# Sample keys and values copied to bf16 in DRAM, value blocks beside the first norm, eight staging tiles, residual input by quarters

**Profile.** One profiled execution on the slowest core, in us unless ns is written; L12 is line 12 of the kernel. 1 busy time (PEld: TensorE's weight loads), 2 busy tenths in 40 slices (PEclk: granted clock), 3 DMA queues, 4 the chain that ended last, 5 costly groups with the idle time before them and its releaser, 6 DMA issues.

```text
span 2174.6 us, 35623 instructions; the slowest of 8 cores (2153.2 to 2174.6 us)
## 1 busy us (share of the span) xinstructions
PE 1907.0 (88%) x12972; PEld 972.2 (45%) x12972; DVE 1052.9 (48%) x2308; ACT 718.7 (33%) x1635; POOL 188.4 (9%) x255
## 2 busy tenths in 40 slices
PE   4999556699988986669989999999999999999891
PEld 1445334346553454445434444444444444444440
DVE  7946687423355034435874333433333333333588
ACT  2111887222135453331354344023112203302235
POOL 2000432001010011110000000000000000000000
PEclk9999667699998997769989999999999999999996
DMA  9354200398991579997034433354244253245503
GB/s 161 65 87 86 43 1 2 74 239 148 172 166 39 98 112 170 167 170 124 1 59 80 78 62 60 58 100 79 34 91 73 50 107 66 54 68 99 102 20 145
DMA packets 72233, 196.11 MB, mean 90 GB/s; under 512 B 18672, under 2 KB 25840, under 8 KB 71424
## 3 DMA queue, kind: packets, MB, share of 16 engines
q0 software_dynamic: 44912, 165.70, 44.8%
q1 hardware_dynamic: 27152, 28.14, 4.4%
HBM read 343.84 MB, written 15.47 MB: 165 GB/s over the span
## 4 chain that ended last, share of the span: by engine, by line
PE 72%; DMA 11%; DVE 9%; issue 4%; ACT 3%; POOL 0%; DVEq 0%; ACTq 0%; SPq 0%; POOLq 0%
PE psb L1562 29%; PE psb L1190 14%; PE psb L1813 10%; DMA ws<-kTs 8%; PE psb L438 4%; DVE RT L114 3%; PE psb L1831 3%; DMA WIN<-w_in_s 2%; PE psb L1126 2%; PE psb L1210 1%; PE psb L1223 1%; ACT D L128 1%; PE psb L503 1%; PE psb L504 1%; DVE LNT L114 1%
## 5 line engine op out<-in xcount | busy, mean ns | idle before, releaser
L1562 PE MATMUL psb<-AT,ws 128*128 128x512 bf16 (+1 forms) x4224 | 667.5, 319 | 11.4 <-ACT AT L128 6.1
L1562 PEld LDWEIGHTS psb<-AT,ws 128*128 128x128 bf16 x4224 | 322.1, 98 | 357.3 <-issue 25.0
L1813 PE MATMUL psb<-ACTG,ws 128*128 128x512 bf16 (+1 forms) x1536 | 240.5, 317 | 2.7 <-DMA ws<-w_down 2.0
L133 ACT ACTIVATE GE<-psb 128x512 f32<-128x512 f32 x88 | 47.9, 594 | 466.3 <-PE psb L1562 466.3
L1813 PEld LDWEIGHTS psb<-ACTG,ws 128*128 128x128 bf16 x1536 | 115.9, 98 | 126.7 <-issue 4.9
L114 DVE TENSOR_TENSOR RT<-RT,psb 128x512 f32<-128x512 f32 (+1 forms) x192 | 92.1, 528 | 129.7 <-PE psb L1813 110.6
L124 DVE SCALAR_TENSOR_TENSOR RT<-RT,psb 128x512 f32<-128x512 f32 (+1 forms) x144 | 69.6, 529 | 174.7 <-PE psb L1190 136.4
L124 DVE SCALAR_TENSOR_TENSOR CA<-GE,CW,CA 128x975 f32<-128x975 f32 (+3 forms) x176 | 125.9, 757 | 55.2 <-ACT CA L128 50.3
L134 DVE COPY GS<-psb 128x64 f32<-128x64 f32 x44 | 9.9, 225 | 273.2 <-ACT GE L128 273.2
L1730 DVE TENSOR_REDUCE SM<-psb 4x1 f32<-4x256 f32 (+2 forms) x100 | 41.5, 416 | 201.3 <-PE psb L1689 200.7
L1190 PE MATMUL psb<-AT,ws 128*128 128x512 bf16 (+1 forms) x768 | 127.1, 322 | 12.1 <-ACT AT L128 11.8
(11 more groups left out here) (236 smaller groups left out, 2486.1 us busy)
## 6 DMA issues: line engine op xcount, KB each, us to landing
ws<-w_gate POOLq DMA_DIRECT2D x22, 1024.0 KB, 8.8
ws<-w_up POOLq DMA_DIRECT2D x22, 1024.0 KB, 8.0
ws<-kTs POOLq DMA_DIRECT2D x16, 1024.0 KB, 34.8
ws<-vs POOLq DMA_DIRECT2D x16, 1024.0 KB, 40.6
ws<-w_down POOLq DMA_DIRECT2D x32, 512.0 KB, 6.3
RT<-xr SPq DMA_DIRECT2D x4, 2180.0 KB, 33.6
ws<-w_out POOLq DMA_DIRECT2D x8, 1024.0 KB, 15.8
ws<-w_k POOLq DMA_DIRECT2D x8, 1024.0 KB, 11.4
```

The lines of the kernel that those rows point to most:

```text
L133: return en.e.activation(out=out, in_=in_, func=AF.Copy)
L1562: ins = pe.e.matmul(ps[:, 0:c1 - c0], W[:, kc, mm * 128:(mm + 1) * 128], self.AT[:, kc, c0:c1], start=(kc == 0), stop=(kc == KC - 1))
L1813: ins = pe.e.matmul(banks[b][:, 0:c1 - c0], W[:, fl, (mo % 2) * 128:(mo % 2 + 1) * 128], self.ACTG[gi % 2][:, fl, c0:c1], start=(fl == 0), ...
```

**Starting point.**

| | before |
|---|---|
| time, median of 3 runs | 2269.52 us (2175.46 to 2354.65) |
| profiled execution, its own time | 2176.9 us |
| span of its slowest core (core 2) | 2174.6 us |
| spans of the eight cores | 2153.2 to 2174.6 us |
| busy share of TensorE, VectorE, ScalarE, GpSimd | 88%, 48%, 33%, 9% |
| share of the chain that ended last: PE, DMA, DVE | 72%, 11%, 9% |
| read from and written to HBM by the core | 343.84 MB, 15.47 MB |
| DMA, mean over the span | 90 GB/s |

**Computes.**

```python
u = x @ w_in
a_out, new_pool = pool_mixer(u[..., :D_POOL], pool_buf, pos0, w_pool, pool_scale)
b_out, new_re, new_im = ssm_mixer(u[..., D_POOL:], ...)      # ends in z * sigmoid(z @ w_glu + b_glu)
mix = concatenate([a_out, b_out], axis=-1) @ w_out
h = layer_norm(ALPHA * x + mix, ln1_g, ln1_b)
# mk, mv: mem @ w_k, mem @ w_v for prompts (also outputs); the cache, per sample, for samples
h = layer_norm(ALPHA * h + cross_attn(h, mk, mv, w_q, w_o), ln2_g, ln2_b)
f, new_conv = conv_ffn(h, conv_buf, w_gate, w_up, conv_w, conv_b, w_down)
y = layer_norm(ALPHA * h + f, ln3_g, ln3_b)
```

**Modification.**

- A new internal DRAM tensor `kvb` of 22 blocks: samples 5 to 15 have their keys and values copied to it, f32 to bf16, DRAM to DRAM. GpSimd issues 4 copies during the input projection and 18 between its `spread` steps of the state-space mixer. Attention then loads these eleven samples from `kvb`; samples 0 to 4 are loaded from f32 as before.
- Value blocks 3 to 7 are queued behind the first norm's sums (before: only block 7), and fewer lie between the blocks of the output projection. ScalarE's evictions follow, six of them between the norm's casts.
- Eight staging tiles in place of four.
- The residual's input (8.7 MB) is loaded in quarters, the first once the first block of `w_out` has landed, the others after key blocks 1, 3 and 7 have been evicted.
- The gate's bias is loaded at the start. In attention VectorE's wait for its reciprocal goes by another counter. In the FFN the second norm's scaling steps come two to a chunk in chunks 2 to 9, and waits for two state outputs are taken from VectorE and ScalarE. Some semaphores have other names.

```diff
@@ -36,6 +36,7 @@
 ORD2 = (tuple(range(16)), tuple(range(8, 16)) + tuple(range(8)))
 ORD3 = (tuple(range(16)), tuple(range(16)))
 SB_BASE = 16640
+KVB0 = 5
 TWO_PI_LO = 6.283185
 MAGIC = 12582912.0
 K1 = 144
@@ -208,6 +209,7 @@
         self.w_o = self.din("w_o", [8, 128, KC, 256])
         self.kTs_d = self.din("kTs", [16, 128, KC, NMEM])
         self.vs_d = self.din("vs", [16, 128, 2, D])
+        self.kvb = nc.dram_tensor("kvb", [22, 128, KC * NMEM], BF16, kind="Internal").ap()
         self.w_gate = self.din("w_gate", [22, 128, KC, 256])
         self.w_up = self.din("w_up", [22, 128, KC, 256])
         self.w_down = self.din("w_down", [4, 8, 128, 8, 256])
@@ -325,7 +327,7 @@
         self.KT = self.sb("KT", [128, KC, NMEM], BF16, OFF_XT)
         self.VV = self.sb("VV", [128, 2, D], BF16, OFF_XT + 8192)
         self.MT = self.sb("MT", [128, KC, NMEM], BF16, OFF_BT + 23040)
-        self.STG = [self.sb("STG%d" % i, [128, 256], F32, OFF_BT + 31232 + 1024 * i) for i in range(4)]
+        self.STG = [self.sb("STG%d" % i, [128, 256], F32, OFF_BT + (31232 if i < 4 else 13568) + 1024 * i) for i in range(8)]
         lo = OFF_A2 + lnt
         self.PB = [self.sb("PB%d" % i, [128, 2, 256], BF16, lo + 1024 * i) for i in range(4)]
         self.SM = [self.sb("SM%d" % i, [128, 8], F32, lo + 4096 + 32 * i) for i in range(4)]
@@ -604,6 +606,8 @@
         pool.wait_ge("up", 1)
         for g in range(4):
             pool.e.dma_start(out=self.WP[g], in_=self.w_pool[g], max_dma_last_dim=8192).then_inc(*pool.dma("win%d" % g, "wp"))
+        pool.wait_ge("up", 4)
+        self.pool_kvb(pool, 0, 4)
 
     def pe_w_pool(self, pe):
         for g in range(4):
@@ -1095,14 +1100,15 @@
         pool.wait_ge("coef", 2)
         pool.wait_ge("cst", 0)
         pool.wait_ge("pt", 7)
-        pool.wait_ge("spool0", 6)
-        pool.wait_ge("spool1", 7)
+        pool.wait_ge("row2", 6)
+        pool.wait_ge("row3", 7)
         self.pool_spread(pool, 0)
         pool.wait_ge("wp", 7)
         for b in range(4):
             pool.e.dma_start(out=self.WG[b], in_=self.w_glu[b], max_dma_last_dim=8192).then_inc(*pool.dma("win%d" % b, "wg"))
         for q in range(1, 8):
             self.pool_spread(pool, q)
+            self.pool_kvb(pool, 4 + (q - 1) * 18 // 6, 4 + min(q, 6) * 18 // 6)
 
     def sp_mix(self, sp):
         sp.wait_ge("fs", 7)
@@ -1149,13 +1156,13 @@
         sp.wait_ge("pssm", 0)
         sp.wait_ge("sssm", 0)
         sp.wait_ge("ztr", (7, 1))
-        sp.e.dma_start(out=self.BG, in_=self.bglu_d).then_inc(*sp.dma("bglu", 0))
-
-
-
-    RING = ([(t, j) for i in range(8) for t, j in (("wo", i), ("wk", i), ("wv", i - 2)) if j >= 0] + [("wv", 6), ("wv", 7)]
-            + [("wq", i) for i in range(8)])
-    KV = [n for i in range(8) for n in (2 * i, 2 * i + 1, 12 + 2 * i, 13 + 2 * i) if i >= 2 or n < 4] + [28, 29, 30, 31]
+
+
+
+    RING = ([("wo", 0), ("wk", 0), ("wo", 1), ("wk", 1), ("wo", 2), ("wk", 2), ("wo", 3), ("wk", 3), ("wo", 4), ("wk", 4), ("wv", 0),
+             ("wo", 5), ("wk", 5), ("wo", 6), ("wk", 6), ("wv", 1), ("wo", 7), ("wk", 7)]
+            + [("wv", i) for i in range(2, 8)] + [("wq", i) for i in range(8)])
+    KV = list(range(10)) + [16, 17] + list(range(10, 14)) + [18, 19, 14, 15] + list(range(20, 32))
 
     def ring(self, tag, i):
         return (self.RING.index((tag, i)) + 2) % 4
@@ -1224,23 +1231,31 @@
                                   start=(kc == 0), stop=(kc == KC - 1))
             ins.then_inc(*pe.sig("kv", n))
 
+    def stg(self, k):
+        return "stg%d" % (k % 8) if k % 8 < 4 else "row%d" % (k % 4)
+
     def act_kv(self, en, n):
         en.wait_ge("kv", n)
         dst = self.KT[:, n, :] if n < 16 else self.VV[:, n % 2, ((n - 16) // 2) * 256:((n - 16) // 2 + 1) * 256]
         copy(en, dst, self.bank_of["kv", n][:, 0:256])
         k = self.KV.index(n)
-        if k >= 4:
-            en.wait_ge("stg%d" % (k % 4), k - 4)
-        copy(en, self.STG[k % 4], self.bank_of["kv", n][:, 0:256]).then_inc(*en.sig("kvA", n))
+        if k >= 8:
+            en.wait_ge(self.stg(k), ("stg", k - 8))
+        copy(en, self.STG[k % 8], self.bank_of["kv", n][:, 0:256]).then_inc(*en.sig("kvA", n))
+
+    def sp_residual(self, sp, q):
+        sp.e.dma_start(out=self.RT[:, 4 * q:4 * q + 4, :], in_=self.xr[:, 4 * q:4 * q + 4, :]).then_inc(*sp.dma("prm%d" % (4 + q), "xr"))
 
     def sp_kv(self, sp):
         for k, n in enumerate(self.KV):
             sp.wait_ge("kvA", n)
+            if n in (1, 3, 7):
+                self.sp_residual(sp, {1: 1, 3: 2, 7: 3}[n])
             if n < 16:
                 dst = self.p_mem_k[n]
             else:
                 dst = self.p_mem_v[n % 2, :, ((n - 16) // 2) * 256:((n - 16) // 2 + 1) * 256]
-            sp.e.dma_start(out=dst, in_=self.STG[k % 4]).then_inc(*sp.dma("stg%d" % (k % 4), k))
+            sp.e.dma_start(out=dst, in_=self.STG[k % 8]).then_inc(*sp.dma(self.stg(k), ("stg", k)))
 
 
 
@@ -1577,11 +1592,12 @@
         for i in range(8):
             self.pe_ring_chunks(pe, "wo", i, self.ABT, "res")
             self.pe_keys(pe, i)
-            if i >= 2:
-                self.pe_values(pe, i - 2)
-        self.pe_values(pe, 6)
+            if i in (4, 6):
+                self.pe_values(pe, i // 2 - 2)
+        self.pe_values(pe, 2)
         self.pe_ln(pe, "1")
-        self.pe_values(pe, 7)
+        for i in range(3, 8):
+            self.pe_values(pe, i)
         need = lambda kc, b: ("lna", ("1", kc, b))
         for i in range(4):
             self.pe_ring_chunks(pe, "wq", i, self.AT, "qT", (0,), need)
@@ -1606,18 +1622,24 @@
                 self.act_square(en, "1", "wo", mo)
             self.act_kv(en, 2 * i)
             self.act_kv(en, 2 * i + 1)
-            if i >= 2:
-                self.act_kv(en, 12 + 2 * i)
-                self.act_kv(en, 13 + 2 * i)
-        self.act_kv(en, 28)
-        self.act_kv(en, 29)
+            if i in (4, 6):
+                self.act_kv(en, 12 + i)
+                self.act_kv(en, 13 + i)
+        self.act_kv(en, 20)
+        self.act_kv(en, 21)
         self.act_ln_stats(en, "1")
-        self.act_kv(en, 30)
-        self.act_kv(en, 31)
+        self.act_kv(en, 22)
+        self.act_kv(en, 23)
+        self.act_kv(en, 24)
+        self.act_kv(en, 25)
         en.wait_ge("gb1", 0)
         en.wait_ge("gc1", 0)
         for kc in range(KC):
             self.act_ln_cast(en, "1", kc, 0)
+            if kc in (3, 7, 10):
+                n = {3: 26, 7: 28, 10: 30}[kc]
+                self.act_kv(en, n)
+                self.act_kv(en, n + 1)
         for n in range(8):
             self.act_ln_cast(en, "1", 2 * n, 1)
             self.act_ln_cast(en, "1", 2 * n + 1, 1)
@@ -1734,7 +1756,7 @@
                 n = its[j][0]
                 dve.wait_ge("smx", j)
                 S_ = self.SM[j % 4]
-                dve.e.reciprocal(out=S_[0:n, 3:4], in_=S_[0:n, 2:3]).then_inc(*dve.sig("rcp", j))
+                dve.e.reciprocal(out=S_[0:n, 3:4], in_=S_[0:n, 2:3]).then_inc(*dve.tick())
             if i >= 2:
                 j = i - 2
                 n = its[j][0]
@@ -1765,10 +1787,22 @@
                 en.wait_ge("o", j)
                 copy(en, self.item_o(its[j]), self.bank_of["o", j].rearrange("p (d k) -> p d k", d=4)[:, :, 0:n]).then_inc(*en.sig("ot", j))
 
+    def pool_kvb(self, pool, n0, n1):
+
+        for n in range(n0, n1):
+            q = KVB0 + n // 2
+            src = self.vs_d[q].rearrange("p t d -> p (t d)") if n % 2 else self.kTs_d[q].rearrange("p k m -> p (k m)")
+            pool.e.dma_start(out=self.kvb[n], in_=src, max_dma_last_dim=8192).then_inc(*pool.dma("kvb", n))
+
     def pool_loads_smp(self, pool):
         for q in range(16):
-            self.wload(pool, self.kv_slot(2 * q), ("kq", q), self.kTs_d[q], KC, NMEM, self.kv_free(2 * q))
-            self.wload(pool, self.kv_slot(2 * q + 1), ("vq", q), self.vs_d[q], 2, D, self.kv_free(2 * q + 1))
+            n = 2 * (q - KVB0)
+            if n == 0:
+                pool.wait_ge("kvb", 21)
+            k = self.kTs_d[q] if n < 0 else self.kvb[n].rearrange("p (k m) -> p k m", k=KC)
+            v = self.vs_d[q] if n < 0 else self.kvb[n + 1].rearrange("p (t d) -> p t d", t=2)
+            self.wload(pool, self.kv_slot(2 * q), ("kq", q), k, KC, NMEM, self.kv_free(2 * q))
+            self.wload(pool, self.kv_slot(2 * q + 1), ("vq", q), v, 2, D, self.kv_free(2 * q + 1))
 
     def pool_loads_o(self, pool):
         for i in range(8):
@@ -1923,16 +1957,15 @@
             self.dve_down(dve, gi)
             for f in range(8 * gi + 16, min(8 * gi + 24, FC)):
                 self.dve_ffn_chunk(dve, f)
-        dve.wait_ge("scv", 0)
-        dve.wait_ge("pcv", 0)
 
     def act_ffn(self, en):
         en.wait_ge("cw", 0)
         en.wait_ge("fl", 0)
         for f in range(FC):
             self.act_ffn_chunk(en, f)
-            if f < KC:
-                self.act_ln_scale(en, "2", f)
+            if 2 <= f < 10:
```

(48 more changed lines are left out.)

**Predicted.** DMA queues set the pace in sample attention. From 2177 us, minus 60 (attention), 14 (value blocks) and 2 (staging), plus 5 (ScalarE copies), gives about 2106; predicted 2108 us, range 2070 to 2165.

**Effect.** Change in run time: -3.0%.

The changed kernel takes 2107.7 us (median of 4 executions, 2107.2 to 2108.9); its ratio to the kernel before is 0.9695, with a 95% interval of 0.9672 to 0.9718. On these terms the kernel before takes 2173.0 and 2175.5 us, so the change saves some 66 us. Stages are read on core 2, which in the kernel before was the slowest; in the changed kernel core 4 is, with a span of 2106.0 us.

What follows compares the result with a forecast made beforehand.

Steps and rivals of the forecast that it cites:

- Attention, forecast 60 us less: Sample attention: eleven of sixteen samples read as bf16, half the source bytes, so the stage ends at 915 us against 976.
- its rivals: Attention loads: elements bound them, bf16 staying 13 us a sample (within slower case, 0.07); or placement, f32 copies near 134 us.
- 41 us until the last eleven samples: Attention: time allowed from the stage's start at 782 us before the eleven bf16 samples begin.
- 8.4 us for each of these: Attention: TensorE's six items per bf16 sample, about 1.4 us each, outlasting the expected 6.5 us load.
- The clock, called an upside: Attention: some upside if the clock rises; a key matmul's minimum is 270 ns, its median 378.
- I count them as free: The 22 copies' 136 us of DMA, mostly in 217 to 435 us at DMA share 0.11 to 0.17, cost nothing.
- Copies at 6.2 us a block: Each of 22 copies to bf16 takes about 6.2 us, at the casting loads' rate of 167 to 170 GB/s.
- Value blocks, forecast 14 us: First norm: four more value blocks of 3.5 us each fill 14 us of PE's time without work.
- without work for about 25 us: First norm, 631 to 660 us less one block: PE has no work for about 25 us.
- Eight staging tiles, forecast 2 us: Eight staging tiles in place of four save perhaps 2 us.
- I give nothing: The moved waits for state outputs were given no saving in the sum.
- Charge of 5 us for ScalarE's copies: Added ScalarE copies between casts were charged 5 us.

**Why the prediction was right.**

The forecast was 2108 us, from a sum of 2106; 2107.7 was measured. The main cause is attention, as forecast: 60 us less, since its loads read half the source bytes for eleven of sixteen samples. That the whole came so close is luck, as its misses nearly cancel. On one side stand 15 us of cost in front of the mixer that were left out, and 5 us that the stages from the output projection to the query projection fell short (5.8 us less, where the terms for value blocks, staging tiles and casts make 11). On the other stand 10 us for the state waits, 5 us for the gate's bias, and 8 us in the FFN that are in part scatter.

- **Attention, forecast 60 us less.** It was 60.1 us less on core 2 (193.9 to 133.8), and loading all samples from f32 again brought it back to 189.7. The reason forecast, source bytes, held against its rivals: a copy of the same blocks left in f32 gave 170 GB/s and 189.7 us, the bf16 one 344 GB/s. So it is neither the elements, whose number is the same, nor where the blocks lie. The size was met by two misses that cancel. The sum had 41 us until the last eleven samples and 8.4 us for each of these; measured were 51.8 us and 7.5 us. 41 us is about what passes until the start of the fifth sample (42.5 us in the changed kernel, 42.9 before), so the sum had one sample too few. The 8.4 us were priced at the low clock; at the high one TensorE was faster. The clock, called an upside, thus belongs to the 60 us: 20 of them are shorter busy time of TensorE, at a granted clock of 0.93 in place of 0.74.
- **Copies, "I count them as free".** This step failed. The first four sat ahead of two 120 KB loads that pooling needs, which then took 15.7 and 17.6 us where 2.6 had been the median. The mixer started 15.7 us later; with the four early copies taken away the pooling stage went from 44.0 to 28.2 us. I had looked at the DMA share of the mixer's stretches and not at who waits for small loads in the stage ahead. The Trainium skill, DMA: Bandwidth & Descriptors, under Queues, rings and completion order, says that each engine takes turns between its queues packet by packet; by that rule a small load shares its engines with each bulk transfer under way. The trace agrees that it is slowed and not shut out: the small loads landed after 15.7 and 17.6 us, the four copies after 23 and 30 us (medians of two each).
- **Copies at 6.2 us a block.** This size was wrong too: they took 9.1 us each (115 GB/s). That alone cost nothing in the changed kernel, where the stages behind the mixer are as long as without copies (gate 34.2 and 34.0 us, projection to the norm's sums 160.5 and 159.7), but it used up the idle queues to the end of the mixer.
- **Value blocks, forecast 14 us.** The step that failed is "without work for about 25 us": between the norm's sums and 661 us TensorE of the kernel before sat idle for 14.1 us and not 25, as query matmuls already ran, slowly, between the casts. Four blocks of 3.5 us moved there therefore lengthened that stage by 6 us (152.9 to 158.6 us), with three waits, 7.3 us in all, for value weights: some 8 us of the 14 were filled. The two traces over the stages from the output projection to the query projection differ by 5.8 us. Yet with the old order of blocks put back, and all else as in the changed kernel, the kernel takes 21 us more, 16.1 of them in these stages: 8 us for the filled idle time and 8 us for waits in the projection that the old order has and the new one has not. The copies and the spread residual come with these waits, and the new order pays for them; what is left over is the 5.8 us.
- **Eight staging tiles, forecast 2 us.** Nowhere run alone. With the copies and the old order TensorE waited 3.2 us for a staging tile ahead of the norm's sums when there were four, and not at all when there were eight.
- **State waits, "I give nothing".** This step failed. In the kernel before VectorE waited 12.4 us for the output of the conv state, ahead of the evictions that free TensorE's banks. With the waits put back the kernel took 2116.9 us, 9 us more.
- **Charge of 5 us for ScalarE's copies.** TensorE's waits for casts around the norm fell from 10.9 to 1.0 us; no such cost is seen, and no run tests it alone.
- **The gate's bias** was not in the sum. In the kernel before it landed at 427.4 us, 9 us into the gate, and ScalarE began its sigmoids only then; asked for at the start it is there in time. The gate is 5.0 us shorter on core 2; over the eight cores it took 35.0 to 39.6 us before and takes 34.0 to 34.5 us now. With the copies alone and the bias asked for late, ScalarE waited 13.6 us for these 4 KB.

The other 8 us, in the FFN, are in part scatter between cores: over the eight cores it took 915.3 to 921.1 us before (mean 918.2) and takes 912.4 to 916.4 us now (mean 914.1), and the kernel before with the copies alone, which has the old FFN code, took 914.2 to 920.0 us (mean 916.5). What is left, 2 to 4 us, may come of the FFN's own edit or not: that edit was not run alone.

By parts: the copies alone bring 1.3% (2144.7 us), all else alone 1.0% (2151.1 us), both together 3.05%, more than the sum. The difference is some 15 us. Ten of them are in the gate and the output projection, where the copies alone cost 11.0 us; against the kernel without them, the changed kernel pays 1.0 us there, since the rest of the change takes bias, residual and weights out of the copies' way.

**What to carry to other kernels.**

A stage bound by loads that cast f32 to bf16 can be shortened by making the bf16 copy earlier, in idle queues: here the loads went from 170 to 344 GB/s, until TensorE set the pace. Price the copy by a measured rate and look for every small load that will be under way with it, above all those of a few KB that an engine waits for at once. Where TensorE is held up by loads at a low clock, count its own busy time as part of what can be won. A part's worth is not the difference of its stage between two traces: the other parts may have made it necessary.

**What the runs showed of the hardware.**

Four kinds of transfer, all with the 16 DMA engines nearly full (shares of 0.96 to 1.05) and 8 cores at work, come to nearly the same HBM traffic of a core, worked out from the written GB/s: loads that cast f32 to bf16, 170 written and 340 read; bf16 loads, 344 read; DRAM copies that cast, 115 written and 230 read, 345 together; DRAM copies in f32, 169 and 169, 338 together. That points to bytes over HBM, both ways, as the limit of about 340 GB/s a core, with writes into SBUF not counted. It is an inference from four rates: what a core alone would get was not run, and nothing here tells a limit of the memory from one of the DMA engines. The Trainium skill, DMA: Bandwidth & Descriptors, under Where 436 GB/s comes from, gives about 358 GB/s as a core's share of its HBM stack; the rates here lie 4 to 6% under it.
